# A weight stream with at most two transfers under way, in place of a queue as deep as the ring

## The edit

SyncE waits, before it issues the transfer that begins at slot n, for the landing of the transfer that begins at slot n - 4, from the third transfer on. At each issue of weights at most one earlier weight transfer has not landed. The waits for the use of the slots stay, and so do the slots, the transfers and their order.

```diff
@@ -66,6 +66,7 @@
 SLOT = 2048
 RING = 16
 PER = 2
+FLIGHT = 2
@@ -331,6 +332,9 @@
                 if n >= RING:
                     for i in range(PER):
                         sp.wait_ge(*used(n + i - RING))
+                if n >= FLIGHT * PER:
+
+                    sp.wait_ge(*loaded(n - FLIGHT * PER))
                 if n == SLOTS - PER:
                     before, last = weights_d[n // PER, :, 0:SLOT], weights_d[n // PER, :, SLOT:2 * SLOT]
```

## The computation

```python
def reference(x, mem, ...):                      # x (1, 512, 2048), mem (1, 256, 2048)
    n = rms_norm(h, g_mix)
    q, k, v, cb, cc, ch, ga, gc = split(n @ w_in)
    y_attn = sliding_window_sink_attention(rope(q), rope(k), v, sinks) @ w_attn_o
    y_conv = gated_short_conv(ch, cb, cc, conv_w) @ w_conv_o
    h = h + (sigmoid(ga) * y_attn + sigmoid(gc) * y_conv) @ w_out
    h = h + memory_cross_attention(rms_norm(h, g_xattn), rms_norm(mem, g_mem), w_xq, w_xkv, w_xo)
    g, u = split(rms_norm(h, g_ffn) @ w_gate_up)
    h = h + (silu(g) * u) @ w_down
    return rms_norm(h, g_final)
```

## Baseline

| what | value |
|---|---|
| time, median of 3 runs | 810.24 us (809.03 to 815.69) |
| time of the profiled execution | 806.94 us |
| its span on the slowest core (3) | 805.4 us; all cores 799.4 to 805.4 us |
| PE busy | 626.9 us, 78% of the span |
| DVE, ACT busy | 88.7 us (11%), 70.0 us (9%) |
| moved by DMA | 264.95 MB, mean 329 GB/s |
| q1 (SyncE's queue), share of 16 engines | 97.4% |
| chain that ended last | DMA ring<-weights 71%, PE 26% |

### Its profile

How to read it: one execution, slowest core, us unless ns; L and a number is a source line. 1 busy time by engine, 2 the same in 40 slices (tenths; PEclk the granted TensorE clock), 3 DMA queues, 4 the chain that set the end, 5 groups by cost and what they waited for, 6 DMA issues and landing times.

```text
span 805.4 us, 6788 instructions; the slowest of 8 cores (799.4 to 805.4 us)
## 1 busy us (share of the span) xinstructions
PE 626.9 (78%) x2662; PEld 252.4 (31%) x2662; DVE 88.7 (11%) x195; ACT 70.0 (9%) x134; POOL 0.2 (0%) x4
## 2 busy tenths in 40 slices
PE   2799987667679999867798877676766779787786
PEld 1343222223237844324332222222222343222222
DVE  1202100302006731001110000000000001000001
ACT  1003010202004410101110000000000000000000
POOL 0000000000000000000000000000000000000000
PEclk9999999999999999998688787888899877877778
DMA  8999999999999999999999999999999999999992
GB/s 251 325 334 332 337 336 332 336 339 334 339 336 340 333 336 339 333 336 340 338 337 336 335 339 335 338 340 335 336 341 338 339 337 336 340 341 337 341 337 115
DMA packets 19858, 264.95 MB, mean 329 GB/s; under 512 B 2290, under 2 KB 2930, under 8 KB 3572
## 3 DMA queue, kind: packets, MB, share of 16 engines
q1 hardware_dynamic: 19392, 263.99, 97.4%
q10 hardware_dynamic: 436, 0.53, 0.3%
HBM read 263.99 MB, written 0.52 MB: 328 GB/s over the span
## 4 chain that ended last, share of the span: by engine, by line
DMA 71%; PE 26%; issue 1%; DVE 1%; ACT 1%; SPq 0%; DVEq 0%; ACTq 0%; another core or an unknown queue 0%
DMA ring<-weights 71%; PE bank L380 7%; PE bank L573 6%; PE bank L405 4%; PE bank L443 2%; PE bank L457 2%; PE bank L392 2%; PE bank L438 1%; PE bank L463 1%; PE bank L650 0%; PE bank L556 0%; SPq L341 0%; PE bank L539 0%; PE bank L712 0%; PE bank L637 0%
## 5 line engine op out<-in xcount | busy, mean ns | idle before, releaser
L405 PE MATMUL bank<-ring,x_t 128*64 128x512 f32 (+1 forms) x960 | 239.3, 653 | 82.3 <-DMA ring<-weights 74.9
L405 PEld LDWEIGHTS bank<-ring,x_t 128*64 128x64 f32 x960 | 85.7, 158 | 227.1 <-issue 221.4
L380 PE MATMUL bank<-ring,hid_t 128*64 128x512 f32 x344 | 100.6, 739 | 25.8 <-DMA ring<-weights 25.7
L380 PE MATMUL bank<-ring,x_t 128*64 128x512 f32 x256 | 65.2, 655 | 30.9 <-DMA ring<-weights 30.8
L380 PEld LDWEIGHTS bank<-ring,hid_t 128*64 128x64 f32 x344 | 31.5, 163 | 94.2 <-issue 94.2
L380 PEld LDWEIGHTS bank<-ring,x_t 128*64 128x64 f32 x256 | 22.3, 148 | 72.6 <-issue 72.6
L380 PE MATMUL bank<-ring,merged_t 128*64 128x512 f32 x112 | 28.7, 663 | 7.9 <-DMA ring<-weights 7.4
L457 PE MATMUL bank<-ring,x_t 128*64 128x512 f32 x128 | 29.2, 597 | 3.5 <-DMA ring<-weights 3.5
L573 PE MATMUL bank<-w_hi,mem_hi 128*128 128x512 f32 x64 | 27.2, 424 | 1.7 <-DVE w_lo L1032 1.7
L573 PE MATMUL bank<-w_lo,mem_hi 128*128 128x512 f32 x64 | 25.8, 404 | 0.0
L573 PE MATMUL bank<-w_hi,mem_lo 128*128 128x512 f32 x64 | 25.5, 398 | 0.0
(11 more groups left out here) (186 smaller groups left out, 295.2 us busy)
## 6 DMA issues: line engine op xcount, KB each, us to landing
ring<-weights SPq DMA_DIRECT2D x123, 2048.0 KB, 45.2
mem_rows<-mem_rows SPq DMA_DIRECT2D x2, 1024.0 KB, 44.4
x_halo<-x_halo SPq DMA_DIRECT2D x1, 1024.0 KB, 16.6
ring<-weights SPq DMA_DIRECT2D x1, 1024.0 KB, 39.5
h<-x_own SPq DMA_DIRECT2D x1, 512.0 KB, 7.1
ring<-weights SPq DMA_DIRECT2D x1, 512.0 KB, 40.4
ring<-weights SPq DMA_DIRECT2D x2, 256.0 KB, 37.3
out_folded<-y SPq DMA_DIRECT2D x1, 256.0 KB, 2.1
```

The source lines that it names most:

```text
L380: mm = nc.tensor.matmul(banks[c][half * T:half * T + T, :], left, slot(n)[:, col:col + BANK], start=first, stop=last)
L405: mm = nc.tensor.matmul(bk[half * T:half * T + T, 0:width], left(k), slot(n)[:, col:col + width], start=k == 0, stop=k == KT - 1)
```

## Expected

The prediction took the weight stream to bound the kernel; about 0 us over the 124 waiting issues plus 1 us allowed for the ends gave 811 us, with a range of 804 to 828 us.

## Measured

The edit cost 0.97% of the run time.

The kernel after takes 817.66 us (median of 10 runs, 811.62 to 822.54), the kernel before 809.66 us beside it (10 runs): ratio 1.0097, with a 95% interval of 1.0065 to 1.0129. The ratio is taken over runs in the faster of the chip's two states, which leaves out one run after, of 819.59 us, so that it is not quite the quotient of the medians. The profiled execution took 816.54 us, with a span of 815.0 us on its slowest core (4); the other cores lie between 802.2 and 809.4 us.

What follows compares the result with a forecast made beforehand.

Steps and rivals of the forecast that it cites:

- The stream bounds the kernel: From 200 to 780 us: DMA engines busy for 1.00 at 337 to 339 GB/s, TensorE for 0.77 to 0.82.
- One step from a landing to the next transfer's first bytes: Added per transfer, from a landing through SyncE to the next transfer's first bytes: at most 2.5 us.
- The other transfer's 6.2 us: Work left in the other transfer under way, claimed to cover the 2.5 us step with 3.7 us to spare.
- The sum over the 124 issues: Total cost of the added step over the 124 weight issues that wait: about 0 us.
- The ends: Allowance for the ends, beside the sum over the 124 issues: 1 us.
- No row shows why a short queue would change the stream's rate: A gain would need a faster stream with a short queue, no cause shown; faster by over 1%: chance 0.10.
- The way to be slower: Engines ending early idle until the slowest lands: 0.2 us in 124 transfers, 25 us, 835 us; slower by over 1%: 0.26.

## Afterwards

### Why the prediction of almost no change was close, and where its zero failed

The main cause of the measured slowdown is that a queue of only two transfers lets the DMA packets of the weight stream get longer, not that it leaves the engines idle. The kernel went from 809.66 to 817.66 us. Mean packets of 16 KB went from 774 to 782 ns and those over 1.5 us from 0.94% to 1.77%, while from 50 us on the DMA share fell below 0.98 in no window of 50 us on any core, and idle engines account for some 1 us of the 8.5 us that the mean rate lost between 25 and 775 us. On a second chip the kernel after took 1.0086 of the kernel before; with three transfers under way it was 1.0004, and with the wait left in but the queue as deep as the ring 0.9987.

- *The stream bounds the kernel, and the queue can be moved from the DMA to SyncE at almost no cost.* Held to within a per cent. It was the rate of the stream, not TensorE, that cost time, and with the wait left in but the queue deep nothing was lost.
- *One step from a landing to the next transfer's first bytes costs 2.5 us at most.* Held: with a single transfer under way the engines are idle for 31% of 8.0 us, which is 2.5 us with the wait for the slowest engine in it.
- *The other transfer's 6.2 us cover that step with 3.7 us to spare, if the sixteen engines land within that.* Mostly held. The spread, from the first to the last of the sixteen landings of a transfer, is 2.9 us on average with two transfers. On core 4 between 80 and 140 us it was 4.3 to 5.6 us, more than the 3.7 us, and there the DMA share fell to 0.98.
- *The sum over the 124 issues is about 0 us.* This term was mis-sized: the time grew by 8 us, 0.065 us for each issue. The sum counted only time in which an engine has nothing to do, and took the length of a packet as given. On core 4 between 100 and 150 us idle engines explain 2 of the 8.6 percent that the rate lost. The rest is packets that took longer.
- *The ends change by 1 us at most.* This allowance for a loss was mis-sized, and its sign was the other one. In the last 20 us before the last weights land the engines are idle for 6.0 us with the deep queue, where they have drifted apart, and for 1.6 us with two transfers, and these 4.4 us made up for about half of the 8.5 us on the mean core. The slowest core, which sets the time, lost more than the mean one: 9.6 us against 4.0 us in the two profiled executions, 6.7 against 4.7 us on the second chip over all runs.
- *No row shows why a short queue would change the stream's rate.* That was true of a gain, and was overlooked for a loss. The kernel before shows that its rate is not fixed: its own packets shorten from 784 ns between 25 and 75 us to 771 ns from 600 us on, while the landings of a transfer's sixteen parts spread out from 3.5 to 11.7 us. The spreading alone is not shown to be the cause of that, since packets shorten over the run with two transfers too, from 795 to 775 ns, where the spread stays at some 3 us.
- *The way to be slower was engines that stand idle behind the slowest, at 835 us.* Right in direction, wrong in mechanism and three times too large in size: 25 us against 8 us, of which idle engines are a small part. That 811 us came within 0.8% of the 817.66 us measured is thus partly luck: the loss of packet length was not thought of, and what the end of the stream gave back made it smaller.

Why packets get longer is shown in part. With the rows of the weights 20 KB apart in DRAM in place of 16 KB, and so the transfers 2.5 MB apart in place of 2 MB, the kernel with two transfers took 797.51 us where the same kernel with rows 16 KB apart took 803.27 us, on one chip, and packets over 1.5 us fell from 1.85% to 1.08%, with the engines held just as close (2.7 us of spread against 2.9 us). So the addresses matter, and closeness of the engines alone does not make packets long. They are not all of it: the deep queue also gains 0.46% from that pitch (795.02 us, ratio 0.9954), so that two transfers still cost some 0.4% with it. What makes up that rest is not settled. Nor is why most of the lost rate (6.0 of 8.5 us) lies in the first 300 us, and whether the engines of one core collide with each other or with those of the core that shares their memory.

### What to carry to other kernels

A queue deeper than the latency needs is not idle slack: between 25 and 775 us the stream ran 1% faster here with the deep queue, in which the sixteen engines drift apart, than with two transfers of 2 MB; with three the kernel was as fast as with the deep queue. The drift has a price at the end of the stream, where the engines do not stop together. When a stream loses rate at a DMA share of 1.00, look at the length of its packets and at the step of their addresses before looking for gaps. Where a queue must be short, try another pitch of the rows in DRAM and three transfers.

### What the runs showed of the hardware

The sixteen DMA engines of a core do not go at one pace: with the deep queue the first and the last landing of one transfer lie 7.7 to 15.2 us apart from 600 us on (means by core), more than a whole transfer of 6.2 us. The stream loses nothing by it while work is queued (339 GB/s), but pays at the end: in the last 20 us before the last weights land, the DMA share is 0.70, where it is 0.92 with two transfers under way (0.77 and 0.90 on the second chip).

When engines stand idle the packets of the others are shorter, but that makes up for only a part: with one transfer under way the engines work for 0.69 of the time (core 5, 150 to 300 us) and move 259 GB/s, which is 0.76 of the 343 GB/s of the deep queue on that core. Packets take 703 ns on average there, 765 ns with the deep queue.

In the kernel after, cores dip in pairs: from 300 to 350 us cores 4 and 5 moved 322 and 326 GB/s, the other six 331 to 340; from 500 to 550 us cores 2 and 3 moved 331 and 326, the other six 333 to 340. From 100 to 150 us all of cores 4 to 7 moved 310 to 319 GB/s, the other four 332 to 335. The Trainium skill, "HBM Reference", section Specifications (TRN2), says that the two cores of a domain share its bandwidth; dips that come in neighbouring pairs agree with that, but both cores of a pair lose at once, so they do not show that one takes from the other, and the dip of four cores is wider than a pair.

A step of 4 KB more between rows of 16 KB gained 0.46% with the deep queue and about 0.9% with two transfers (1.0086 to 0.9993). The Trainium skill, "DMA: Bandwidth & Descriptors", section Latency and other measured facts, tells of tiles of 128 rows of 16 KB whose rate falls when the rows lie 512 KB or more apart, and comes back with 4 KB added to a pitch of 4 MB, and it calls channels that are hit in step an inference. These runs agree in direction at a pitch of 16 KB, where the rows lie back to back, with a far smaller effect.
